# The rotary turn of a two-layer transformer's attention: rows swapped by on-chip transfers instead of by a matrix product

## Chip, cores and metric

The kernel runs on one core of one Trainium2 chip. The metric is the time of one execution on the device in microseconds (us); lower is better. A core has five engines that run side by side and meet through semaphores: TensorE (PE in the rows, its weight loads PEld), VectorE (DVE), ScalarE (ACT), GpSimd (POOL) and SyncE (SP, which here only issues transfers). Transfers between memories are issued on an engine's queue and carried out by 16 DMA engines beside the others.

## What is computed

The reference is a model of two layers on 512 latent tokens and 256 context tokens, model width 1024, all in f32. Each layer projects its normed input to the columns of four head groups: A (global attention), B (windowed attention), C (gated linear attention) and D (an mLSTM). It joins the four results, projects back and runs an MLP. The change is in groups A and B, where queries and keys of the latent tokens are normed per head of 64 and then turned:

```python
def apply_rope(x, cos, sin):
    x1, x2 = xf[..., 0::2], xf[..., 1::2]
    y = jnp.stack([x1 * c - x2 * s, x1 * s + x2 * c], axis=-1).reshape(x.shape)
...
    q = apply_rope(rms_norm(heads(z[0]), p['g_q_a']), cos, sin)
    k = apply_rope(rms_norm(heads(z[1]), p['g_k_a']), cos, sin)
```

So each feature of a head needs its neighbour's value as well: y = x * cos + swapped(x) * (signed) sin.

## The kernel before

Features lie on the 128 partitions and tokens along the free axis. Groups A and B have six such feature tiles `ft[0]` to `ft[5]` of 128 x 768 (512 latent tokens, then 256 context tokens): two of queries and one of keys for A, the same for B. Their gains are in `gqk`.

In each layer the input projection `in_proj` runs over 12 weight slots of 256 columns. A slot's f32 weights are split into a high part by ACT (`split_hi`, L1003) and a low part by POOL (L853), and PE multiplies three pairs of parts (L3021). The work of groups C, A and B is threaded into it: after each half of a projection group every engine runs one step q of its `gla_step(l, q)`, in the order of the program. The six feature tiles are prepared at q = 41 to 46, inside the last two slots (10 and 11; each has two groups of token tiles, which DVE copies out of PSUM as `ro`, L1853). With i = q - 41:

- ACT: `squares(l, i + 1)` (L1232) writes the squares of tile i + 1 to `rab`; then `roots(l, i)` turns the mean squares in PSUM into 1/rms by Ln (L1238) and Exp (L1241). `squares` of tile 3, 4 or 5 first waits until tile 0, 1 or 2 is finished (`qk_ready`), since it reuses that tile's buffer.
- PE: `turn(l, i)` (L2987) multiplies `ft[i]` by `gswap`, a 128 x 128 matrix that swaps neighbouring rows, negates one of each two and holds the gains; then `mean_squares(l, i)` (L2974, L2976) sums squares over each head.
- DVE: `turned(l, i)` makes rt = ft * gain * cos (L2078), st = product in PSUM * sin (L2081) and rt + st (L2082); then it makes `gswap` for tile i + 1 (L1936); then `normed(l, i - 1)` multiplies by 1/rms into `ft` (L2091 for latent tokens, L2093 for context tokens) and counts `qk_ready`.

At q = 44, 45 and 46 ACT and DVE also work on the gate of group C: a sigmoid of `ro` in three ACT instructions (L1120 to L1122) and a product on DVE (L1929). After the projection, `attention(l)` starts on PE (L3054) once all six tiles are finished.

Each engine runs its instructions strictly in the order of the program, so a wait holds up all that stands behind it on that engine. SP issues the weight loads, the others none.

## Time and profile before

| | |
|---|---|
| median of 3 runs | 1859.57 us (1857.29 to 1862.29) |
| profiled execution, its own time | 1855.7 us |
| span of that execution in the trace | 1853.7 us |
| busy: PE / DVE / ACT / POOL | 92% / 64% / 44% / 15% of the span |
| mean granted TensorE clock | 0.969 of full speed |
| tile preparation in the trace | 277 to 315 us (first layer), 1285 to 1317 us (second layer) |

The profiled execution is 3.9 us below the median of the runs. The span is the traced stretch from the first to the last instruction, 2.0 us less than the time of the same execution. Busy shares are means over a span with many stages; what a stage waits for is read from the rows of that stage.

### The profile page before, as it was taken

To read this page: it belongs to the slowest core of one execution; us is meant where nothing else is said; L and a number is where in the kernel's file an instruction comes from. 1 tells how busy PE (TensorE), PEld (TensorE's weight loads), DVE (VectorE), ACT (ScalarE), POOL (GpSimd) and SP (SyncE) were. 2 spreads that over 40 slices of the span, in tenths; PEclk is the share of its full clock that TensorE was granted. 3 is DMA by queue.
4 is the path that set the end of the run, shared out by engine and by line. 5 is a ranking of instruction groups with operands and counts; after the bars stand their busy time and mean duration, and the time that the engine had idled before them with its cause. 6 is when DMAs were issued, how large, how long until landed. Compare 5 with 4: busy or idle time off the path is not lost. (4 is left out here: it accounts for less than half of the span.)

```text
span 1853.7 us, 29004 instructions
## 1 busy us (share of the span) xinstructions
PE 1712.6 (92%) x11828; PEld 1511.4 (82%) x11828; DVE 1187.4 (64%) x1676; ACT 822.6 (44%) x1242; POOL 283.9 (15%) x220
## 2 busy tenths in 40 slices
PE   6999999889898999999999978899888979999998
PEld 4778897667777989999899958778677777989897
DVE  5374637666438796886987955654766484647472
ACT  5333315546218534535435463232655274536261
POOL 0233622202110000000000023462312200000000
PEclk9899999999998999999999989999999989999999
DMA  9441113000236447357176123121300246446341
GB/s 379 156 165 46 47 46 120 18 1 2 112 122 260 165 157 308 115 199 311 68 283 226 45 71 131 69 103 58 114 1 1 114 158 252 163 178 229 113 182 46
DMA packets 43518, 247.18 MB, mean 133 GB/s; under 512 B 5604, under 2 KB 7050, under 8 KB 24714
## 3 DMA queue, kind: packets, MB, share of 16 engines
q1 hardware_dynamic: 43402, 245.55, 35.8%
q8 instruction: 83, 1.36, 0.3%
q14 instruction: 33, 0.27, 0.0%
HBM read 218.79 MB, written 26.74 MB: 132 GB/s over the span
## 5 line engine op out<-in xcount | busy, mean ns | idle before, releaser
L3371 PE MATMUL ps<-op_hi,w_hi 128*128 128x384 f32 x896 | 307.3, 343 | 22.0 <-DVE xT L2546 9.2
L853 POOL TENSOR_TENSOR w_lo<-raw,w_hi 128x512 fp32r<-128x512 f32 x124 | 175.9, 1449 | 975.0 <-ACT w_hi L1003 952.4
L3371 PE MATMUL ps<-op_lo,w_hi 128*128 128x384 f32 x896 | 304.3, 340 | 0.0
L3371 PE MATMUL ps<-op_hi,w_lo 128*128 128x384 f32 x896 | 304.1, 339 | 0.0
L3371 PEld LDWEIGHTS ps<-op_hi,w_hi 128*128 128x128 f32 x896 | 170.8, 191 | 29.8 <-issue 27.0
L1489 ACT ACTIVATE w_hi<-raw 128x1024 fp32r<-128x1024 f32 x96 | 101.6, 1060 | 199.7 <-PE ps L3371 140.0
L3371 PEld LDWEIGHTS ps<-op_lo,w_hi 128*128 128x128 f32 x896 | 170.9, 191 | 0.0
L3371 PEld LDWEIGHTS ps<-op_hi,w_lo 128*128 128x128 f32 x896 | 170.8, 191 | 0.0
L1425 ACT ACTIVATE w_hi<-raw 128x1024 fp32r<-128x1024 f32 x80 | 82.4, 1054 | 148.5 <-PE ps L3334 127.0
L3021 PE MATMUL ps<-w_hi,h_hi 128*128 128x256 f32 x448 | 132.6, 296 | 5.3 <-POOL w_lo L853 5.3
L3293 PE MATMUL ps<-op_hi,w_hi 128*128 128x256 f32 x448 | 127.9, 286 | 8.7 <-DVE hid L2396 4.1
L2500 DVE TENSOR_TENSOR w_lo<-raw,w_hi 128x1024 fp32r<-128x1024 f32 x96 | 115.9, 1217 | 20.3 <-ACT w_hi L1489 20.1
L3293 PE MATMUL ps<-op_lo,w_hi 128*128 128x256 f32 x448 | 127.4, 284 | 0.0
L3293 PE MATMUL ps<-op_hi,w_lo 128*128 128x256 f32 x448 | 127.3, 284 | 0.0
L3021 PE MATMUL ps<-w_hi,h_lo 128*128 128x256 f32 x448 | 126.2, 282 | 0.0
L3021 PE MATMUL ps<-w_lo,h_hi 128*128 128x256 f32 x448 | 126.1, 281 | 0.0
L3334 PE MATMUL ps<-hid_hi,w_hi 128*128 128x512 f32 x256 | 102.5, 401 | 3.8 <-DVE hid_lo L2401 3.8
L2322 DVE TENSOR_TENSOR w_lo<-raw,w_hi 128x1024 fp32r<-128x1024 f32 x80 | 95.2, 1221 | 16.1 <-ACT w_hi L1425 16.1
L3334 PE MATMUL ps<-hid_hi,w_lo 128*128 128x512 f32 x256 | 101.9, 398 | 0.0
L3334 PE MATMUL ps<-hid_lo,w_hi 128*128 128x512 f32 x256 | 101.8, 398 | 0.0
L1301 ACT ACTIVATE prob<-ps,nb 128x768 f32<-128x768 f32 (+3 forms) x80 | 59.7, 749 | 79.8 <-DVE se L2120 43.0
L3293 PEld LDWEIGHTS ps<-op_hi,w_hi 128*128 128x128 f32 x448 | 86.1, 192 | 10.9 <-issue 10.4
(375 smaller groups left out, 3949.0 us busy)
## 6 DMA issues: line engine op xcount, KB each, us to landing
raw<-w_big SPq DMA_DIRECT2D x96, 1024.0 KB, 6.2
raw_m<-w_modl SPq DMA_DIRECT2D x21, 1024.0 KB, 6.2
op_hi<-op_cache SPq DMA_DIRECT2D x21, 768.0 KB, 4.7
op_lo<-op_cache SPq DMA_DIRECT2D x21, 768.0 KB, 6.2
raw<-w_modl SPq DMA_DIRECT2D x14, 1024.0 KB, 4.9
op_hi<-op_cache SPq DMA_DIRECT2D x21, 512.0 KB, 3.9
op_lo<-op_cache SPq DMA_DIRECT2D x21, 512.0 KB, 5.1
first_mod<-w_modl SPq DMA_DIRECT2D x8, 1024.0 KB, 20.9
```

The costliest lines, as they stand in the source:

```text
L853: ins = nc.gpsimd.tensor_tensor(w_lo[r][:, ks, :], raw[0][:, ks, :], w_hi[r][:, ks, :].bitcast(F32), ALU.subtract)
L1301: nc.scalar.activation(prob[u % 2][:, hb, 0:T - lo], bank(2 * hb, lo, T - lo), ACT.Exp, bias=nb[:, u % 2, hb:hb + 1], scale=1.0, accum_out ...
L1425: nc.scalar.activation(w_part1(w_hi[r], P_, c_), w_part1(raw_of1(P_), P_, c_), ACT.Copy).then_inc(sem("mw_hi"), 1)
L1489: nc.scalar.activation(chunk(w_hi[r], c_), src, ACT.Copy).then_inc(sem("mw_hi"), 1)
L2322: v.tensor_tensor(w_part1(w_lo[r], P_, c_), w_part1(raw_of1(P_), P_, c_), w_part1(w_hi[r], P_, c_).bitcast(F32), ALU.subtract).then_inc(se ...
L2500: v.tensor_tensor(chunk(w_lo[r], c_), src, chunk(w_hi[r], c_).bitcast(F32), ALU.subtract).then_inc(sem("mw_lo"), 1)
L3021: ins = mm(pair(g, (j - j0) * 256, 256), (h_hi, h_lo)[hl][:, k, cols(j)], w[:, k, :], start=(k == 0 and q == 0), stop=(k == KD - 1 and q = ...
L3293: ins = mm(bank(base + g, 0, HALF1), wide(w)[:, k, g * P:(g + 1) * P], ops[hl][:, k, :], start=(P_ in FRESH and k == 0 and x == 0), stop=( ...
L3334: ins = mm(bank(4 + g % 4), w[:, k, m * P:(m + 1) * P], (hid_hi1, hid_lo1)[hl][:, k, :], start=(k == 0 and x == 0), stop=(k == KD - 1 and ...
L3371: ins = mm(bank(base + g, 0, h), wide(w)[:, k, g * P:(g + 1) * P], ops[hl][:, k, 0:h], start=(p in FRESH and k == 0 and q == 0), stop=(k = ...
```

## The change

The product of PE with `gswap` is taken out, and with it `gswap` and the constant swap matrix. In its place ACT, in `squares`, issues two transfers from its own queue before it squares the tile: one copies the odd rows of `ft[i]` (64 partitions x 512 f32, 128 KB) to the even rows of `st[i % 3]`, the other the even rows to the odd ones. DVE then makes st = st * swapped gain * sin in one instruction, where the sign now lies in the constant `sin`. `st` has three buffers instead of two, and the swapped gains are four more columns per layer of the constants.

```diff
-    st = [place(f"st{i}", RX + 5 * TB + i * 2048, [SEQ]) for i in range(2)]
+    st = [place(f"st{i}", RX + 5 * TB + i * 2048, [SEQ]) for i in range(3)]
...
+    def swap_landed(l, i):
+
+        return slot_landed(3 + i % 3), 16 + 32 * (2 * l + i // 3 + 1)
...
                 if i >= 3:
                     act.wait_ge(sem("qk_ready"), 6 * l + i - 2)
+                for x in range(2):
+                    nc.scalar.dma_start(st[i % 3][x::2, :], ft[i][1 - x::2, 0:SEQ]).then_inc(swap_landed(l, i)[0], 16)
                 nc.scalar.activation(rab[i % 3][:, 0:n], ft[i][:, 0:n], ACT.Square).then_inc(sem("sqab_ready"), 1)
...
-                if -1 <= i < 5:
-                    v.tensor_scalar(gswap[:], swap, gqk[:, G_OF[i + 1]:G_OF[i + 1] + 1], None,
-                                    ALU.mult).then_inc(sem("gswap_ready"), 1)
...
+                s4 = lvec(l, LV_GSW, 4)
+                v.tensor_scalar(gqk_swap[:, 0:4:2], s4[:, 0:4:2], HD ** -0.5, None, ALU.mult)
+                step(v.tensor_copy(gqk_swap[:, 1:4:2], s4[:, 1:4:2]))
...
-                dve.wait_ge(sem("rot_done"), 6 * l + i + 1)
-                step(v.tensor_tensor(st[i % 2][:], bank(6 + i % 2), sin, ALU.mult))
-                v.tensor_tensor(rt[i % 3][:], rt[i % 3][:], st[i % 2][:], ALU.add).then_inc(sem("turned"), 1)
+                dve.wait_ge(*swap_landed(l, i))
+                step(v.scalar_tensor_tensor(st[i % 3][:], st[i % 3][:], gqk_swap[:, G_OF[i]:G_OF[i] + 1], sin,
+                                            ALU.mult, ALU.mult))
+                v.tensor_tensor(rt[i % 3][:], rt[i % 3][:], st[i % 3][:], ALU.add).then_inc(sem("turned"), 1)
...
-                    turn(l, q - PREP_AT)
                     mean_squares(l, q - PREP_AT)
...
-            def turn(l, i):
-
-                if i == 0:
-                    pe.wait_ge(sem("yc_ready"), TILES * l + n_q(l) // P)
-                if i >= 2:
-                    pe.wait_ge(sem("turned"), 6 * l + i - 1)
-                pe.wait_ge(sem("gswap_ready"), 6 * l + i + 1)
-                pe.wait_ge(sem("ft_ready"), FEATS * l + 8 + i)
-                mm(bank(6 + i % 2), gswap[:], ft[i][:, 0:SEQ], start=True, stop=True).then_inc(sem("rot_done"), 1)
```

What this does to the order is shown at three places of the second layer, where the bounds of the prediction lie. A row is an instruction: line, operation, output and inputs with their buffer numbers, shape, and the semaphores that it waits for. Line numbers differ between the two kernels.

TensorE at step i = 4, halfway through the last slot; before, then of the change:

```order
L3021 MATMUL ps<-w_hi1_53,h_hi_90 128x256
L3021 MATMUL ps<-w_hi1_53,h_lo_91 128x256
L3021 MATMUL ps<-w_lo1_55,h_hi_90 128x256
L2987 MATMUL ps<-ft4_129,gswap_175 128x512 [waits ft_ready,gswap_ready,turned]
L2974 MATMUL ps<-rab1_179,cst_58 128x512 [waits lnab_done,sqab_ready]
L3021 MATMUL ps<-w_hi1_53,h_hi_90 128x256 [waits vt_ready]
```

```order
L3017 MATMUL ps<-w_hi1_53,h_hi_91 128x256
L3017 MATMUL ps<-w_hi1_53,h_lo_92 128x256
L3017 MATMUL ps<-w_lo1_55,h_hi_91 128x256
L2980 MATMUL ps<-rab1_179,cst_58 128x512 [waits lnab_done,sqab_ready]
L3017 MATMUL ps<-w_hi1_53,h_hi_91 128x256 [waits vt_ready]
```

One product and the wait for `gswap_ready` and `turned` are gone; the wait for ACT's squares (`sqab_ready`) and Ln (`lnab_done`) stays.

ScalarE from the squares of tile 4 to those of tile 5; before, then of the change:

```order
L1122 ACTIVATE sig_r_139<-sig_r_139 128x768 [waits act_step]
L1232 ACTIVATE rab1_179<-ft4_129 128x512 [waits qk_ready,ft_ready]
L1238 ACTIVATE rab0_178<-ps,eps_77 128x512 [waits msab_ready]
L1241 ACTIVATE rab0_178<-rab0_178 128x512 [waits lnab_done]
L1120 ACTIVATE sig_r_139<-ro_141 128x256 [waits gate_part,vt_ready]
L1121 ACTIVATE sig_r_139<-sig_r_139 128x256 [waits act_step]
L1122 ACTIVATE sig_r_139<-sig_r_139 128x256 [waits act_step]
L1232 ACTIVATE rab2_180<-ft5_130 128x768 [waits qk_ready,ft_ready]
```

```order
L1126 ACTIVATE sig_r_140<-sig_r_140 128x768 [waits act_step]
L1237 DMA st1_185<-ft4_130 64x512 [waits qk_ready,ft_ready]
L1237 DMA st1_185<-ft4_130 64x512
L1238 ACTIVATE rab1_179<-ft4_130 128x512
L1244 ACTIVATE rab0_178<-ps,eps_77 128x512 [waits msab_ready]
L1247 ACTIVATE rab0_178<-rab0_178 128x512 [waits lnab_done]
L1124 ACTIVATE sig_r_140<-ro_142 128x256 [waits gate_part,vt_ready]
L1125 ACTIVATE sig_r_140<-sig_r_140 128x256 [waits act_step]
L1126 ACTIVATE sig_r_140<-sig_r_140 128x256 [waits act_step]
L1237 DMA st2_186<-ft5_131 64x512 [waits qk_ready,ft_ready]
L1237 DMA st2_186<-ft5_131 64x512
L1238 ACTIVATE rab2_180<-ft5_131 128x768
```

Two issues now stand ahead of each square, behind the same waits.

VectorE at steps 3 and 4; before, then of the change:

```order
L1929 TENSOR_TENSOR ro_141<-ro_141,sig_r_139 128x3x256 [waits sigmoid_ready]
L2078 SCALAR_TENSOR_TENSOR rt0_181<-ft3_128,gqk_80,cst_58 128x512 [waits qk_ready]
L2081 TENSOR_TENSOR st1_185<-ps,cst_58 128x512 [waits rot_done]
L2082 TENSOR_TENSOR rt0_181<-rt0_181,st1_185 128x512 [waits dve_step]
L1936 TENSOR_SCALAR gswap_175<-cst_58,gqk_80 128x128
L2091 TENSOR_TENSOR ft2_127<-rt2_183,rab2_180 128x512 [waits rab_ready,turned]
L2093 SCALAR_TENSOR_TENSOR ft2_127<-ft2_127,gqk_80,rab2_180 128x256
L1853 COPY ro_141<-ps 128x2x256 [waits big_done]
```

```order
L1935 TENSOR_TENSOR ro_142<-ro_142,sig_r_140 128x3x256 [waits sigmoid_ready]
L2084 SCALAR_TENSOR_TENSOR rt0_181<-ft3_129,gqk_80,cst_58 128x512 [waits qk_ready]
L2087 SCALAR_TENSOR_TENSOR st0_184<-st0_184,gqk_swap_81,cst_58 128x512 [waits slot_landed3]
L2089 TENSOR_TENSOR rt0_181<-rt0_181,st0_184 128x512 [waits dve_step]
L2098 TENSOR_TENSOR ft2_128<-rt2_183,rab2_180 128x512 [waits rab_ready,turned]
L2100 SCALAR_TENSOR_TENSOR ft2_128<-ft2_128,gqk_80,rab2_180 128x256
L1859 COPY ro_142<-ps 128x2x256 [waits big_done]
```

`gswap` is gone, `st` is read from SBUF instead of PSUM, and its wait is for the transfers instead of for PE.

## Rows read from the trace of the kernel before

**Rows 1.** The page: busy time, share of the span, instructions.

```profile
PE 1712.6 (92%) x11828; PEld 1511.4 (82%) x11828; DVE 1187.4 (64%) x1676; ACT 822.6 (44%) x1242; POOL 283.9 (15%) x220
```

**Rows 2.** Windows (PE, PEld, DVE, ACT, POOL busy; clock; DMA): second layer, step 3.

```profile
1299.30:1305.50 6.20, 4.73 (x30) 3.57 (x29) 5.12 (x7) 4.76 (x9) 4.09 (x3) 1.00 0.20 32
```

**Rows 3.** Timeline of PE: start, us, instruction, [idle before <-releaser].

```profile
277.38 1.02 PE L2987 MATMUL ps<-ft,gswap 128*128 128x512 f32 x2
278.24 1.02 PE L2974 MATMUL ps<-rab,cst 128*128 128x512 f32 x2
...
1305.57 1.10 PE L2987 MATMUL ps<-ft,gswap 128*128 128x512 f32 x2 [1.54 <-DVE rt L2082]
...
1311.05 1.02 PE L2974 MATMUL ps<-rab,cst 128*128 128x512 f32 x2
...
1317.11 0.48 PE L3054 MATMUL ps<-ft,ft 64*128 64x256 f32 x1 [1.78 <-DVE ft L2093]
```

**Rows 4.** Groups of instructions by line: busy, mean ns | idle before.

```profile
L2081 DVE TENSOR_TENSOR st<-ps,cst 128x512 f32<-128x512 f32 x12 | 8.2, 684 | 4.0 <-PE ps L2987 4.0
```

**Rows 5.** Timeline of DVE, second layer.

```profile
1297.19 1.33 DVE L1936 TENSOR_SCALAR gswap<-cst,gqk 128x128 f32<-128x128 f32 x1
1298.44 1.79 DVE L2091 TENSOR_TENSOR ft<-rt,rab 128x512 f32<-128x512 f32 x1
1301.27 0.96 DVE L1929 TENSOR_TENSOR ro<-ro,sig_r 128x768 f32<-128x768 f32 x1 [1.04 <-ACT sig_r L1122]
...
1305.19 0.28 DVE L1936 TENSOR_SCALAR gswap<-cst,gqk 128x128 f32<-128x128 f32 x1
1305.38 0.68 DVE L2091 TENSOR_TENSOR ft<-rt,rab 128x512 f32<-128x512 f32 x1
1305.98 0.48 DVE L2093 SCALAR_TENSOR_TENSOR ft<-ft,gqk,rab 128x256 f32<-128x256 f32 x1
...
1310.10 0.74 DVE L2078 SCALAR_TENSOR_TENSOR rt<-ft,gqk,cst 128x512 f32<-128x512 f32 x1
1311.25 0.69 DVE L2081 TENSOR_TENSOR st<-ps,cst 128x512 f32<-128x512 f32 x1 [0.41 <-PE ps L2987]
...
1312.59 0.68 DVE L2091 TENSOR_TENSOR ft<-rt,rab 128x512 f32<-128x512 f32 x1
1315.37 0.69 DVE L1853 COPY ro<-ps 128x512 f32<-128x512 f32 x1 [2.10 <-PE ps L3021]
```

**Rows 6.** Timeline of ACT, second layer.

```profile
1294.66 1.91 ACT L1003 ACTIVATE w_hi<-raw 128x2048 fp32r<-128x2048 f32 x1 [1.50 <-PE ps L3021]
...
1306.55 0.84 ACT L1232 ACTIVATE rab<-ft 128x768 f32<-128x768 f32 x1 [2.34 <-DVE ft L2093]
```

**Rows 7.** Timeline of POOL, second layer.

```profile
1296.65 6.74 POOL L853 TENSOR_TENSOR w_lo<-raw,w_hi 128x512 fp32r<-128x512 f32 x4 [13.12 <-ACT w_hi L1003]
```

**Rows 8.** Timeline of SP's queue: start and us of an issue.

```profile
5.68 6.70 SPq L617 DMA_DIRECT2D first_mod<-w_modl  x8
...
1507.56 0.32 SPq L668 DMA_DIRECT2D op_cache<-op_hi  x1
1507.92 0.43 SPq L668 DMA_DIRECT2D op_cache<-op_lo  x1
```

**Rows 9.** Transfers by line: KB each, median us to landing.

```profile
first_mod<-w_modl SPq DMA_DIRECT2D x8, 1024.0 KB, 20.9
...
op_cache<-op_hi SPq DMA_DIRECT2D x7, 512.0 KB, 2.9
...
wg<-gla_gate SPq DMA_DIRECT2D x2, 128.0 KB, 7.0
```

**Rows 10.** Timeline of DVE, first layer.

```profile
303.15 1.22 DVE L1853 COPY ro<-ps 128x1024 f32<-128x1024 f32 x1 [3.37 <-PE ps L3021]
...
310.94 0.48 DVE L2093 SCALAR_TENSOR_TENSOR ft<-ft,gqk,rab 128x256 f32<-128x256 f32 x1
313.11 0.69 DVE L1853 COPY ro<-ps 128x512 f32<-128x512 f32 x1 [1.70 <-PE ps L3021]
```

More of the change, by code:

```diff
@@ L81 @@
 LEVELS = (64, 32, 16, 8, 4, 2, 1)
-C_IDENT, C_BLOCK, C_SWAP = 0, P, 2 * P
-C_COS = 3 * P
+C_IDENT, C_BLOCK = 0, P
+C_COS = 2 * P
 C_SIN = C_COS + SEQ
@@ L102 @@
 LV_BG = 69
-LV = 71
+LV_GSW = 71
+LV = 75
 V_ALL = V_L + LV
@@ L179, in build @@
     gqk = keep("gqk", [4])
+    gqk_swap = keep("gqk_swap", [4])
     se = keep("se", [2, 4])
@@ L190, in build @@
     block = cst[:, C_BLOCK:C_BLOCK + P]
-    swap = cst[:, C_SWAP:C_SWAP + P]
     cos = cst[:, C_COS:C_COS + SEQ]
@@ L271, in build @@
     h_mlps, op_his, op_los = (h_mlp, h_mlp1), (op_hi, op_hi1), (op_lo, op_lo1)
-    gswap = place("gswap", mod_acc_at, [P])
     ms_c = place("ms_c", mod_acc_at + 512, [TILES * 4])
@@ L2069, in gains @@
                 v.tensor_scalar(gqk[:, 0:4:2], g4[:, 0:4:2], HD ** -0.5, None, ALU.mult)
-                step(v.tensor_copy(gqk[:, 1:4:2], g4[:, 1:4:2]))
+                v.tensor_copy(gqk[:, 1:4:2], g4[:, 1:4:2])
+                s4 = lvec(l, LV_GSW, 4)
+                v.tensor_scalar(gqk_swap[:, 0:4:2], s4[:, 0:4:2], HD ** -0.5, None, ALU.mult)
+                step(v.tensor_copy(gqk_swap[:, 1:4:2], s4[:, 1:4:2]))
                 v.tensor_scalar(nsink[:], rowc[:, 0:4], -1.0, None, ALU.mult)
@@ L3531, in _constants @@
     c[:, C_BLOCK:C_BLOCK + P] = (p[:, None] // HD == p[None, :] // HD)
-    sw = np.zeros((P, P), np.float32)
-    e = np.arange(0, P, 2)
-    sw[e + 1, e] = -1.0
-    sw[e, e + 1] = 1.0
-    c[:, C_SWAP:C_SWAP + P] = sw
     t = np.arange(SEQ)
@@ L3544, in _constants @@
     c[:, C_COS:C_COS + SEQ] = np.cos(ang).T[idx]
-    c[:, C_SIN:C_SIN + SEQ] = np.sin(ang).T[idx]
+    c[:, C_SIN:C_SIN + SEQ] = np.where(p % 2 == 0, -1, 1)[:, None] * np.sin(ang).T[idx]
     for d in range(2):
@@ L3588 @@
         vrows.append(a["b_gla_gate"][l])
+        vrows += [np.tile(a[n][l].reshape(-1, 2)[:, ::-1].reshape(-1), 2)[None] for n in ("g_q_a", "g_k_a", "g_q_b", "g_k_b")]
         g = np.zeros((P, 2, P), np.float32)
```

## Prediction

> **What bounds the kernel now.** I read the page first. PE is busy for 92% of the span, DVE for 64%, ACT for 44% [rows 1]. That is a mean over many stages, so the next view is the timeline of the stage that the change touches: the six tile preparations at the end of each layer's projection, in us from the span's start.
>
> On PE's timeline [rows 3] the reader is to see that PE works through this stage almost without a pause. A turn and the mean squares behind it stand between two runs of projection products. The turn is two passes; from its start to that of the mean squares 277.38 to 278.24, 0.86 us, go by. PE pauses at two kinds of place. One is in the second layer, 1.54 us ahead of the turn at 1305.57. The row names DVE's sum `rt`; by the order of the program the wait that opens last is that for `gswap`, which DVE made at 1305.19 to 1305.47 [rows 5]. The other is the start of attention, 1.78 us behind the last DVE product `ft`, at 1317.11 in the second layer and likewise in the first. In the window of that first pause PE is at a clock of 1.00 [rows 2], so durations from here can be moved about in this stage as they are.
>
> The other engines have room, but not much. DVE idles 1.70 us and 2.10 us ahead of the last copy `ro` of each layer [rows 5, 10]: this is what DVE may come late by before it holds up attention. ACT waits 2.34 us for `ft` before the squares of tile 5 in the second layer [rows 6]: that wait ends by DVE, not by PE.
>
> **What the change removes.** Twelve turns of 0.86 us, six in each layer, go from an engine that has no other pause here: 6 x 0.86 = 5.2 us a layer. In the second layer the pause of 1.54 us for `gswap` goes too. If nothing else came late, the first layer would gain 5.2 us and the second 6.7 us, 11.9 us in all. DVE loses a `gswap` of about 0.2 us from start to start (1305.19 to 1305.38) per tile.
>
> **What it adds.** DVE's `st` becomes an instruction of the form of L2078, at its undisturbed 0.74 us against 0.68 us, the mean of L2081 [rows 4, 5], so I count 0.06 us more per tile; slowed instances are dealt with below. The other additions to DVE, two small instructions per layer ahead of the stage, lie in its idle time there. The smaller array of constants, loaded at the very start, I count at nothing; it could only help.
>
> ACT issues 24 transfers. No row shows ACT issuing one; the nearest rows are SP's. There the first of a pair takes 0.32 us and the second starts 0.36 us after the first and takes 0.43 us [rows 8]: 0.79 us a pair. The upper bound is the eight issues in the crowded start, 6.70 / 8 = 0.84 us each, 1.7 us a pair. The lower bound is nothing: where the waits are open, the issue can go ahead while ACT's previous instruction still runs; the split ahead of tile 3's pair, for one, lasts 1.91 us [rows 6]. I take nothing where the wait is already open, and 0.79 us where the wait opens last.
>
> A transfer moves 128 KB. The nearest rows for landing are a store of 512 KB from SBUF at 2.9 us and a load of 128 KB in a queue behind others at 7.0 us [rows 9]. I take 2.9 us, since nothing stands ahead of these in ACT's queue, and 3.3 us from the first issue until both have landed (the second starts 0.36 us later). Who needs it, and when? The shortest stretch between the squares of a tile and its `st` is that of tile 5 in the second layer: the squares start at 1306.55 [rows 6] and `st` at 1311.25 [rows 5], 4.7 us later. In the shortened stage I get 3.8 us for it (below). So 3.3 us is hidden everywhere, by DVE's work on other tiles; without that cover it would cost 3.3 us a tile.
>
> **The sum, first layer.** Between the copies of slot 11's two groups DVE works from 303.15 to 310.94 + 0.48 = 311.42, 8.27 us [rows 10]; without one `gswap` and with two `st` that becomes 8.27 - 0.2 + 0.1 = 8.2 us. The copies wait for PE and stand 313.11 - 303.15 = 9.96 us apart; without two turns that is 8.2 us. The slack goes whole, and the two just meet. I take 0.3 us for what sticks out: gain 5.2 - 0.3 = 4.9 us.
>
> **The sum, second layer.** Here a chain through ACT and DVE becomes the bound. ACT's split at 1294.66 starts when PE has ended slot 10's last group [rows 6]; two turns less bring this 1.7 us forward. Behind it stand without a gap: squares, roots, the sigmoid, DVE's product L1929, which already waits 1.04 us for that sigmoid [rows 5], the turn of tile 3, and `normed` of tile 2, ending at 1305.98 + 0.48 = 1306.46. This chain has no turn of PE in it. So the end of `normed` moves only to 1306.46 - 1.7 - 0.2 = 1304.6. Only then may ACT issue tile 5's transfers (0.79 us) and square it (0.84 us): ready at 1306.2. PE would come to tile 5's mean squares, now at 1311.05 [rows 3], at 1311.05 - 6.7 = 1304.4. It waits 1.8 us, a new wait: 6.7 - 1.8 = 4.9 us. Queued behind it are those mean squares and the last half of the projection, and attention waits for both.
>
> DVE: from the end of `normed` of tile 2 to that of tile 4, 12.59 + 0.68 = 1313.27, 6.8 us passed, of which 0.41 us was a wait for a turn and 0.2 us `gswap`. With 0.1 us more for two `st` it takes 6.3 us, up to 1310.9. The last copy waits for PE at 1315.37 [rows 5] and could start at 1315.37 - 4.9 = 1310.5. It starts 0.4 us late: gain 4.5 us. Tile 5's transfers, issued at 1304.6, are needed at about 1308.4 (1304.6 + copy 0.6, tile 4's turn 2.1, `normed` 0.6, L1929 0.4, L2078 0.7 less overlaps): the 3.8 us above.
>
> The sum is 4.9 + 4.5 = 9.4 us. What follows attention waits for its own predecessors, not for a clock, so I carry the gain to the end: 1855.7 - 9.4 = 1846.3 for the profiled execution, and, as this stands 3.9 us below the median, **1859.6 - 9.4 = 1850.2 us** for the median of runs.
>
> **The rivals.** (1) *All hidden*: `normed` and the sigmoid shift with PE after all, gain 11.9 us, 1847.7. Against it stands the wait for the sigmoid [rows 5].
>
> (2) *The issues lie on ACT's path every time*, for instance because ACT's queue takes them only when the previous instruction is done. In the second layer the pairs for tiles 3 and 4 then lengthen the chain above, by 2 x 0.79 to 2 x 1.7 us: gain 7.8 down to 6.0 us, 1851.8 to 1853.6.
>
> (3) *The new `st` is slowed by POOL.* While POOL makes a low part, 1296.65 to 1303.39 [rows 7], DVE's `gswap` takes 1.33 instead of 0.28 us and a product of two SBUF tiles 1.79 instead of 0.68 us [rows 5]; up to 1.1 us each. Before, `st` read PSUM and SBUF; now it reads two SBUF tiles, so those of tiles 2 and 3 can be caught, on the chain above in the second layer: gain 9.4 - 2.2 = 7.2 us, 1852.4. I leave it out of the sum because POOL's window moves forward with the split and as many DVE instructions as before fall into it. The Trainium skill, page "SBUF — State Buffer", section "Who interferes with whom", says it as a rule: a DVE instruction with two SBUF inputs contends with a GpSimd instruction that reads SBUF. By that rule the new form is a loss wherever POOL runs; the trace agrees for the product at 1.79 us, and not for L1929, which took 0.96 us inside the same window.
>
> (4) *The transfers land late.* At 7.0 us [rows 9] tile 5 of the second layer waits 3.2 us, the others hardly: gain 6.2 us, 1853.4. Each further us costs both layers at several tiles. At about 10 us the gain is gone, within 0.3%.
>
> (5) *Slower*: a landing like that of the first weight loads, 20.9 us [rows 9]. Tiles 3 to 5 may be sent only when tiles 0 to 2 are finished, so each layer has two such waits in a row, of which some 7 us each are covered: 2 x 2 x 14 = 56 us lost against 11.9 us saved, 1904. It decides from some 11 us on. For it speaks only that a transfer's place among the 16 DMA engines isn't ours to choose; against it, that these are moved by little other traffic at the time (DMA share 0.20 [rows 2]).
>
> **How the numbers follow.** The forecast, with gains of 7.5 to 10.5 us, gets 0.48; rival 1 0.10; rivals 2, 3 and the mild case of 4, with 5.6 to 7.5 us, 0.12; a gain or loss under 5.6 us, by 4 at 8 to 11 us or by several small delays, 0.22; rival 5, 0.08. A measurement of this kernel can tell about 0.3%, 5.6 us, from no change. Faster is then 0.48 + 0.10 + 0.12 = 0.70, same 0.22, slower 0.08. The likeliest case's own range is 1849 to 1852. For 8 in 10 the range runs from rival 1 less a us of scatter, 1846.5, to no change at 1860: it leaves out rival 5 and the tails.
>
> **What would show it.** Right: no L2987 on PE; PE's steps 0.86 us closer; in the second layer a PE wait of 1 to 2.5 us for ACT's squares of tile 5; DVE's last copy `ro` without idle time ahead of it; no DVE wait for the transfers. Wrong: DVE idle ahead of `st` with a transfer as releaser (4, 5), squares that start 0.8 us behind an ACT instruction that ended with their waits open (2), `st` at 1.8 us (3), or attention starting earlier by 9 us in sum while the end does not move.

## Result and profile after

The changed kernel takes 1843.51 us (median of 8 runs, 1840.94 to 1847.28) against 1858.47 us (8 runs, 1851.84 to 1862.29): a ratio of 0.9923, interval 0.9907 to 0.9939. That is 15 us; the forecast was 9.4 us, and even rival 1, with everything hidden, gave only 11.9 us. The time lies below the range. In a second measurement on another chip the same kernel had 1846.17 us against 1855.71, ratio 0.994 (0.9923 to 0.9957), 9.5 us; the two intervals overlap. The profiled execution took 1847.24 us.

The page, busy time and DMA queues; it answers to [rows 1]:

```profile
PE 1701.3 (92%) x11804; PEld 1508.5 (82%) x11804; DVE 1184.3 (64%) x1668; ACT 822.8 (45%) x1242; POOL 283.8 (15%) x220
...
q10 hardware_dynamic: 1920, 3.15, 0.5%
```

24 products fewer on TensorE, and a new queue, ScalarE's. Next the timeline of PE; the stage of the first layer and, from 1296.20 on, that of the second (rows 3 in the changed kernel):

```profile
277.86 1.02 PE L2980 MATMUL ps<-rab,cst 128*128 128x512 f32 x2
...
309.79 0.48 PE L3050 MATMUL ps<-ft,ft 64*128 64x256 f32 x1 [1.78 <-DVE ft L2100]
...
1296.20 1.10 PE L2980 MATMUL ps<-rab,cst 128*128 128x512 f32 x2 [0.70 <-ACT rab L1244]
1302.71 2.05 PE L2980 MATMUL ps<-rab,cst 128*128 128x512 f32 x2 [2.68 <-ACT rab L1244]
...
1311.75 0.48 PE L3050 MATMUL ps<-ft,ft 64*128 64x256 f32 x1 [1.78 <-DVE ft L2100]
```

In the first layer the stage, from the first swap or mean squares to attention, lasted 314.85 - 277.38 = 37.47 us before [rows 3] and now 309.79 - 277.86 = 31.93 us. The rows of the kernel before at which attention begins in the first layer and the stage in the second, beside [rows 3]:

```profile
314.85 0.48 PE L3054 MATMUL ps<-ft,ft 64*128 64x256 f32 x1 [1.78 <-DVE ft L2093]
...
1285.37 1.02 PE L2987 MATMUL ps<-ft,gswap 128*128 128x512 f32 x2
```

In the second layer the wait for `gswap` is gone and two waits for ScalarE's squares have come, 0.70 us for tile 4 and 2.68 us for tile 5; the pair of mean squares behind the second takes 2.05 us instead of 1.02. The windows say why: in this execution the clock fell behind that wait (columns as in [rows 2]).

```profile
1295.00:1300.00 5.00, 4.30 (x31) 3.49 (x29) 4.97 (x7) 2.83 (x6) 1.61 (x1) 1.00 0.59 196
1300.00:1305.00 5.00, 2.32 (x5) 1.19 (x5) 4.93 (x9) 2.05 (x3) 0.00 (x0) 0.71 0.28 108
1305.00:1310.00 5.00, 4.97 (x26) 4.68 (x24) 0.78 (x2) 1.74 (x2) 0.00 (x0) 0.61 0.00 0
```

0.71 and 0.61 are means of 2.4 and 1.2 GHz within the window. In the second profile of the same kernel (after_again, below) the same wait, 2.72 us, was followed by a clock of 1.00. Its timeline of PE, and its windows (PE busy; clock; DMA):

```profile
1287.15 1.02 PE L2980 MATMUL ps<-rab,cst 128*128 128x512 f32 x2
...
1309.58 1.10 PE L2980 MATMUL ps<-rab,cst 128*128 128x512 f32 x2 [2.72 <-ACT rab L1244]
...
1315.71 0.48 PE L3050 MATMUL ps<-ft,ft 64*128 64x256 f32 x1 [1.78 <-DVE ft L2100]
```

```profile
1305.00:1310.00 5.00, 2.28 (x18) 1.00 0.59 238
1310.00:1315.00 5.00, 3.94 (x28) 1.00 0.02 3
```

There the stage lasted 1315.71 - 1287.15 = 28.56 us, against 1317.11 - 1285.37 = 31.74 us before. So I read the second layer's stage from that one: 3.2 us gained. It is the better case. Eight profiles show this order of work with three buffers for the squares (this one, after_again, and the six kernels below that only move tiles in it). In five of them the clock fell to 1.2 GHz about the end of this wait, and the stage took 30.0 to 31.4 us; in the other three it took 28.6 to 28.7 us. In the five profiles of the kernel before and of the kernels made from it the clock stayed at 2.4 GHz through the stage.

The timeline of ACT, second layer (to [rows 6]), with the issues as rows of ACT's queue (ACTq):

```profile
1293.68 1.12 ACTq L1237 DMA_DIRECT2D st<-ft  x2
1294.85 0.63 ACT L1238 ACTIVATE rab<-ft 128x512 f32<-128x512 f32 x1 [0.38 <-issue]
...
1299.63 1.47 ACTq L1237 DMA_DIRECT2D st<-ft  x2
1301.15 0.84 ACT L1238 ACTIVATE rab<-ft 128x768 f32<-128x768 f32 x1 [3.23 <-issue]
```

A pair of issues takes 1.12 us where its wait was open, and then begins beside the activation before it, of which 0.38 us stick out for this tile 4 (ACT idle ahead of the square: nothing for tile 3, 0.33 to 0.90 us for the others); for tile 5, whose wait opens last, the pair takes 1.47 us, all on the path. The transfers by line (to [rows 9]), and VectorE's timeline at tile 5 (to [rows 5]):

```profile
st<-ft ACTq DMA_DIRECT2D x24, 128.0 KB, 2.1
```

```profile
1303.05 0.74 DVE L2084 SCALAR_TENSOR_TENSOR rt<-ft,gqk,cst 128x512 f32<-128x512 f32 x1
1303.71 0.74 DVE L2087 SCALAR_TENSOR_TENSOR st<-st,gqk_swap,cst 128x512 f32<-128x512 f32 x1
1304.49 0.69 DVE L2089 TENSOR_TENSOR rt<-rt,st 128x512 f32<-128x512 f32 x1
```

They land after 2.1 us in the median and 4.9 us at most, and no `st` has idle time ahead of it, in either layer: the transfers are hidden, as forecast.

The stages together gained 5.5 + 3.2 = 8.7 us, at full clock. The rest of the 15 us is elsewhere. Followed along VectorE's rows, the changed kernel wins time in stretches that the change doesn't touch, above all in the second layer's MLP, at full clock in both. VectorE's sum there follows every group of 24 products of 128x512; its rows in the kernel before (a repeat) and in the changed one (a repeat):

```profile
1644.39 0.75 DVE L2407 SCALAR_TENSOR_TENSOR xT<-ps,modall,xT 128x512 f32<-128x512 f32 x1 [2.09 <-PE ps L3334]
1649.99 0.75 DVE L2407 SCALAR_TENSOR_TENSOR xT<-ps,modall,xT 128x512 f32<-128x512 f32 x1 [4.85 <-PE ps L3334]
```

```profile
1641.08 0.75 DVE L2414 SCALAR_TENSOR_TENSOR xT<-ps,modall,xT 128x512 f32<-128x512 f32 x1 [1.98 <-PE ps L3330]
1646.58 0.75 DVE L2414 SCALAR_TENSOR_TENSOR xT<-ps,modall,xT 128x512 f32<-128x512 f32 x1 [4.74 <-PE ps L3330]
```

5.60 us a group before, 5.50 us after: 233 and 229 ns a product, of the same instruction on the same shape. The change doesn't touch these products, but it moves their operands: the array of constants is 512 bytes smaller per partition, two small tiles grow by 32 bytes each and one of 32 bytes is new, and all large tiles of activations, laid behind them, lie 416 bytes lower. The experiments follow both tracks: the addresses, and the new wait.

### The profile page after: what moved, and what is told of

The parts are those of the page before. It is cut to its first block and busy times, and to the rows that moved or that the text cites. A ratio compares the mean times of both kernels' runs of the same rounds, so it can differ in the third digit from the quotient of the medians.

```text
span 1845.3 us, 28960 instructions
## 1 busy us (share of the span) xinstructions
PE 1701.3 (92%) x11804; PEld 1508.5 (82%) x11804; DVE 1184.3 (64%) x1668; ACT 822.8 (45%) x1242; POOL 283.8 (15%) x220
## 5 line engine op out<-in xcount | busy, mean ns | idle before, releaser
L3367 PE MATMUL ps<-op_hi,w_hi 128*128 128x384 f32 x896 | 307.2, 343 | 21.7 <-DVE xT L2553 9.1
L3367 PE MATMUL ps<-op_lo,w_hi 128*128 128x384 f32 x896 | 304.0, 339 | 0.0
L3367 PE MATMUL ps<-op_hi,w_lo 128*128 128x384 f32 x896 | 304.0, 339 | 0.0
L3367 PEld LDWEIGHTS ps<-op_hi,w_hi 128*128 128x128 f32 x896 | 170.7, 191 | 29.4 <-issue 26.7
L3367 PEld LDWEIGHTS ps<-op_lo,w_hi 128*128 128x128 f32 x896 | 171.0, 191 | 0.0
L3367 PEld LDWEIGHTS ps<-op_hi,w_lo 128*128 128x128 f32 x896 | 170.7, 191 | 0.0
L3017 PE MATMUL ps<-w_hi,h_hi 128*128 128x256 f32 x448 | 133.0, 297 | 5.7 <-POOL w_lo L857 5.7
L3289 PE MATMUL ps<-op_hi,w_hi 128*128 128x256 f32 x448 | 127.4, 284 | 8.5 <-DVE hid L2403 4.1
L3289 PE MATMUL ps<-op_hi,w_lo 128*128 128x256 f32 x448 | 126.9, 283 | 0.0
L3289 PE MATMUL ps<-op_lo,w_hi 128*128 128x256 f32 x448 | 126.9, 283 | 0.0
L3017 PE MATMUL ps<-w_hi,h_lo 128*128 128x256 f32 x448 | 126.6, 283 | 0.0
L3017 PE MATMUL ps<-w_lo,h_hi 128*128 128x256 f32 x448 | 126.5, 282 | 0.0
L3330 PE MATMUL ps<-hid_hi,w_hi 128*128 128x512 f32 x256 | 102.4, 400 | 3.9 <-DVE hid_lo L2408 3.9
L3330 PE MATMUL ps<-hid_hi,w_lo 128*128 128x512 f32 x256 | 101.1, 395 | 0.0
L3330 PE MATMUL ps<-hid_lo,w_hi 128*128 128x512 f32 x256 | 100.9, 394 | 0.0
L3289 PEld LDWEIGHTS ps<-op_hi,w_hi 128*128 128x128 f32 x448 | 85.9, 192 | 10.4 <-issue 10.3
```

The lines of the kernel that those rows point to most:

```text
L3017: ins = mm(pair(g, (j - j0) * 256, 256), (h_hi, h_lo)[hl][:, k, cols(j)], w[:, k, :], start=(k == 0 and q == 0), stop=(k == KD - 1 and q = ...
L3289: ins = mm(bank(base + g, 0, HALF1), wide(w)[:, k, g * P:(g + 1) * P], ops[hl][:, k, :], start=(P_ in FRESH and k == 0 and x == 0), stop=( ...
L3330: ins = mm(bank(4 + g % 4), w[:, k, m * P:(m + 1) * P], (hid_hi1, hid_lo1)[hl][:, k, :], start=(k == 0 and x == 0), stop=(k == KD - 1 and ...
L3367: ins = mm(bank(base + g, 0, h), wide(w)[:, k, g * P:(g + 1) * P], ops[hl][:, k, 0:h], start=(p in FRESH and k == 0 and q == 0), stop=(k = ...
```

## Experiments

Each ratio is to the kernel before on the same chip.

**Addresses.** Two repeats and two shifts, side by side. before_again is the kernel before, unchanged: 

> The kernel before, unchanged, for a second trace and more timed runs. Theory A (the stage gained what its trace shows, some 8 to 9 us, and the other 6 us of the measured 15 us come from a profiled execution of the kernel before that was quick by chance): the median stays near 1858 us, and the time of a single execution scatters by 5 us or more together with its mean granted clock. Theory B (the rest comes from the shift of the large tiles by 416 bytes): says nothing of this run but that its MLP products in the second layer keep the pace of 5.59 us for 24.

Measured: 1856.38 us, ratio 1.0003 (0.999 to 1.0017), and 5.60 us for 24 products.

after_again is the changed kernel, unchanged: 

> The changed kernel, unchanged, for a second trace. Theory A: median near 1843 us; where the execution is quicker than the first profiled one, the low-clock stretch behind TensorE's wait for ScalarE in the second layer's preparation (1303 to 1322 us there) is shorter or missing, worth up to 6 us. Theory B: the pace of 5.52 us for 24 products in the second layer's MLP comes back in this trace.

Measured: 1846.17 us, ratio 0.994 (0.9923 to 0.9957). The pace comes back, at 5.50 us for 24, as theory B has it. Theory A is right in part: on this chip the kernel before is 2.8 us quicker than in the first measurement (1855.71 us against 1858.47) and the changed kernel 2.7 us slower, so 5.4 of the first 15 us do not come again.

before_shift is the kernel before with 32 bytes of padding ahead of the large tiles:

```diff
     col = keep("col", [TILES, 2, 4, 4])
+    pad = keep("pad", [8])
```

> The kernel before with 32 unused bytes per partition ahead of the large tiles, so that they lie at the same place within 64 bytes as in the changed kernel. Theory B: 3 to 6 us faster than the kernel before, with the MLP products of the second layer at 5.52 us for 24. Theory A: within 2 us of the kernel before.

Measured: 1856.38 us, ratio 0.9997 (0.9984 to 1.0009); products of 512 columns ran faster and those of 256 slower (table below). So the theory fails in this form: the same place within 64 bytes brings neither the changed kernel's pace nor its time.

after_unshift is the changed kernel with 416 bytes at the same place:

```diff
     col = keep("col", [TILES, 2, 4, 4])
+    pad = keep("pad", [104])
```

> The changed kernel with 416 unused bytes per partition ahead of the large tiles, which puts them exactly where they lay before the change. Theory B: 3 to 6 us slower than the changed kernel, the MLP products at 5.59 us for 24 again. Theory A: within 2 us of the changed kernel, near 1843 us.

Measured: 1852.73 us, ratio 0.9977 (0.9965 to 0.9988): with its large tiles where they were before, the changed kernel loses 6.6 us, and the pace of its products is that of the kernel before.

**The new wait.** square_first puts the square ahead of the issues, in the changed kernel:

```diff
+                nc.scalar.activation(rab[i % 3][:, 0:n], ft[i][:, 0:n], ACT.Square).then_inc(sem("sqab_ready"), 1)
                 for x in range(2):
                     nc.scalar.dma_start(st[i % 3][x::2, :], ft[i][1 - x::2, 0:SEQ]).then_inc(swap_landed(l, i)[0], 16)
-                nc.scalar.activation(rab[i % 3][:, 0:n], ft[i][:, 0:n], ACT.Square).then_inc(sem("sqab_ready"), 1)
```

> The changed kernel with ScalarE's square of a tile issued ahead of the two transfers instead of behind them. Theory (the issues stand on ScalarE's path where its wait opens last): the pair took 1.12 to 1.47 us there, so TensorE's wait of 2.68 us for the squares of tile 5 in the second layer becomes 1.1 to 1.6 us, its wait of 0.70 us for tile 4 goes, and attention in the second layer starts 1 to 2 us earlier against the start of the stage; the time is 1 to 2.5 us under the changed kernel's 1846.2 (more if the low clock behind that wait goes too). Rival (what is late is VectorE's product of tile 2, the issue only runs beside it): the wait stays at 2.2 us or more and the time at 1846. Second rival: the transfers now start 0.85 us later and VectorE waits for them ahead of st in tile 5: up to 1 us of idle time there.

Measured: 1843.66 us, ratio 0.9937 (0.9916 to 0.9957). PE's timeline:

```profile
1300.37 1.10 PE L2980 MATMUL ps<-rab,cst 128*128 128x512 f32 x2 [0.21 <-ACT rab L1244]
1306.65 1.10 PE L2980 MATMUL ps<-rab,cst 128*128 128x512 f32 x2 [2.46 <-ACT rab L1244]
```

The wait for tile 4 goes, that for tile 5 falls by only 0.26 us: nearer to the first rival. The order of issue and square matters less than when VectorE ends the product of tile 2, on which both wait. The second rival falls: no `st` has idle time ahead of it. The stage takes 27.73 us instead of 28.56; the time is not to be told from the changed kernel's.

rab4 gives the squares four buffers and lets them, and the transfers, wait accordingly (each `rab[i % 3]` becomes `rab[i % 4]`, and `rt` and `st` lie one tile further up):

```diff
-    rab = [place(f"rab{i}", RX + i * TB, [T]) for i in range(3)]
+    rab = [place(f"rab{i}", RX + i * TB, [T]) for i in range(4)]
...
+                if i >= 4:
+                    act.wait_ge(sem("qk_ready"), 6 * l + i - 3)
                 if i >= 3:
-                    act.wait_ge(sem("qk_ready"), 6 * l + i - 2)
+                    act.wait_ge(sem("turned"), 6 * l + i - 2)
```

> The changed kernel with four buffers for ScalarE's squares instead of three, so that the square of tile 5 needs only the turn of tile 2 and the finished tile 1, no longer the finished tile 2. Theory (TensorE's wait for tile 5 comes from the buffer's release by VectorE): the wait of 2.68 us falls under 0.5 us, the granted clock stays at 1.00 from 1300 to 1320 us, and attention of the second layer starts 1 to 3 us earlier against the start of the stage; time 1842 to 1845. Rival (VectorE's chain is the bound of the stage in any case): TensorE's wait goes, but attention starts within 0.5 us of where it did, and the time is 1846.

Measured: 1846.39 us, ratio 0.9941 (0.9925 to 0.9958). PE's timeline, then VectorE's last instruction ahead of attention and GpSimd's low part beside it:

```profile
1303.62 1.10 PE L2982 MATMUL ps<-rab,cst 128*128 128x512 f32 x2 [0.29 <-ACT rab L1246]
...
1311.70 0.79 PE L3052 MATMUL ps<-ft,ft 64*128 64x256 f32 x1 [3.73 <-DVE ft L2102]
```

```profile
1310.16 1.48 DVE L2102 SCALAR_TENSOR_TENSOR ft<-ft,gqk,rab 128x256 f32<-128x256 f32 x1
```

```profile
1310.06 5.15 POOL L857 TENSOR_TENSOR w_lo<-raw,w_hi 128x512 fp32r<-128x512 f32 x4 [10.19 <-ACT w_hi L1007]
```

TensorE's wait for tile 5 falls from 2.7 to 0.29 us, so it did come from the buffer; but the wait turns up again ahead of attention, 3.73 instead of 1.78 us, ended by VectorE. The stage takes 28.11 us. The rival is right: VectorE's chain is the next bound, 0.4 us behind. Of the 3.73 us, 1.0 us is its last instruction, which runs beside GpSimd's next low part here and takes 1.48 instead of 0.48 us. The clock did not stay at 1.00 as the theory had it: it fell to 1.2 GHz during the wait ahead of attention.

gswap2 gives the kernel before a second `gswap`, which VectorE makes ahead of `turned(l, i)` instead of behind it:

```diff
+    gswaps = [gswap, place("gswap1", RX + 5 * TB + 4096, [P])]
...
+                if -1 <= i < 5:
+                    v.tensor_scalar(gswaps[(i + 1) % 2][:], swap, gqk[:, G_OF[i + 1]:G_OF[i + 1] + 1], None,
+                                    ALU.mult).then_inc(sem("gswap_ready"), 1)
                 if 0 <= i < 6:
                     turned(l, i)
-                if -1 <= i < 5:
-                    v.tensor_scalar(gswap[:], swap, gqk[:, G_OF[i + 1]:G_OF[i + 1] + 1], None,
-                                    ALU.mult).then_inc(sem("gswap_ready"), 1)
...
-                mm(bank(6 + i % 2), gswap[:], ft[i][:, 0:SEQ], start=True, stop=True).then_inc(sem("rot_done"), 1)
+                mm(bank(6 + i % 2), gswaps[i % 2][:], ft[i][:, 0:SEQ], start=True, stop=True).then_inc(sem("rot_done"), 1)
```

> The kernel before with two buffers for the scaled swap matrix, each made a tile ahead, so that no product waits for it. Theory (the pause of 1.54 us in the second layer was for that matrix): the pause goes, attention of the second layer starts 1.0 to 1.6 us earlier against the start of the stage, nothing changes in the first layer; time 1855 (1.0 to 1.6 us under the kernel before, less than a measurement tells). Rival (the pause was for the turned buffer, as the row names it): it stays at 1.5 us and the time is the same.

Measured: 1854.08 us, ratio 0.9987 (0.9975 to 0.9998). The pause of 1.54 us [rows 3] is gone, and the second layer's stage takes 29.94 us instead of 31.74. So it was for `gswap`, not for the buffer that the row names, and of the 3.2 us that the change gains in this stage 1.8 could be had without it.

no_transfers leaves out the transfers of the changed kernel, and so the swap of the rows:

```diff
-                for x in range(2):
-                    nc.scalar.dma_start(st[i % 3][x::2, :], ft[i][1 - x::2, 0:SEQ]).then_inc(swap_landed(l, i)[0], 16)
...
-                dve.wait_ge(*swap_landed(l, i))
-                step(v.scalar_tensor_tensor(st[i % 3][:], st[i % 3][:], gqk_swap[:, G_OF[i]:G_OF[i] + 1], sin,
+                step(v.scalar_tensor_tensor(st[i % 3][:], ft[i][:, 0:SEQ], gqk_swap[:, G_OF[i]:G_OF[i] + 1], sin,
```

> The changed kernel without the 24 transfers and the waits for them: VectorE's st reads the tile itself, so the swap of neighbouring rows is left out. Theory (the transfers' landing is hidden, only their issue on ScalarE costs): TensorE's wait of 2.68 us in the second layer falls to 1.1 to 1.6 us, the first layer's stage ends within 0.7 us of the changed kernel's, and the time is 1 to 2.5 us under 1846.2. Rival (the transfers also cost by contention for SBUF or the DMA engines): instructions of VectorE and TensorE in both stages become shorter, and the time falls by 4 us or more.

Measured: 1843.13 us, ratio 0.9922 (0.9904 to 0.9939). The waits fall to 0.21 and 1.58 us, the stage to 27.11 us; the first layer's takes 31.92 us, as with transfers (31.93). So the transfers cost 28.56 - 27.11 = 1.45 us in the second layer, through the waits that their issue lengthens, and nothing in the first; no sign of contention. The time, 3.0 us below after_again's, is not to be told from the changed kernel's.

**Which addresses.** before_at_after moves four small tiles of the kernel before, 416 bytes together, behind the large ones:

```diff
-    p_before = keep("p_before", [P], BF16)
...
-    se = keep("se", [2, 4])
-    es = keep("es", [2, 4])
...
-    dcb = keep("dcb", [4, TILES])
...
     END = RV + 6 * 260 * 4 + 6 * 256 * 4 + 6 * 512 * 4
...
+    cur[0] = END
+    p_before = keep("p_before", [P], BF16)
+    se = keep("se", [2, 4])
+    es = keep("es", [2, 4])
+    dcb = keep("dcb", [4, TILES])
```

> The kernel before, with four small tiles (416 bytes together) placed behind the large ones instead of ahead of them, so that all large tiles of activations lie at the very addresses that they have in the changed kernel; no instruction is added, removed or moved. Theory (a part of the gain comes from where the tiles lie, whatever the kernel): TensorE's products run at the changed kernel's pace, start to start at full granted clock 229 to 230 ns instead of 233.3 for 512 columns and 115 instead of 117 for the projection's 256 columns, and the time falls by what the changed kernel lost when its tiles were put back, 1852.7 against 1846.2, so 5 to 8 us: about 1849. Rival (the pace belongs to the changed kernel's order of work): 233.3 and 117 ns, and the time of the kernel before, 1855.8.

Measured: 1854.19 us, ratio 0.9974 (0.9959 to 0.999). The pace is the changed kernel's, form by form (table), and the work (span times mean granted clock, as in the table) falls by 6.7 us; the time falls by 1.9 us in the medians and 3.9 us in the mean spans, since the mean clock fell as well. The theory holds for the pace and half for the time.

after_pad32 is the changed kernel with `keep("pad", [8])` where after_unshift has its 416 bytes; after_pad64 and after_pad96 have 16 and 24 elements there.

> The changed kernel with 32 bytes of padding ahead of the large tiles, which then lie 384 bytes below those of before (a multiple of 128) instead of 416. Theory (the pace goes with the address within 64 or 128 bytes): the pace of before comes back, 233.3 ns, 118.3 and 117 ns, and the time is that of the changed kernel with its tiles at the addresses of before, 1851 to 1854. Rival (the pace goes with which tiles lie how far apart or in which large block): 229 ns and 115 ns stay, time 1844 to 1847.

Measured: 1859.56 us, ratio 1.0011 (0.9993 to 1.0028). With 32 bytes of padding the changed kernel is no faster than the one before. But the pace is not that of before: 384 columns take 176.7 ns, which no run had shown. The slower time comes out, the period of 128 does not, and the rival's pace does not either.

after_pad64: 

> The changed kernel with 64 bytes of padding ahead of the large tiles. Theory 128 (the pace goes with the address within 128 bytes): the tiles then lie as in the kernel before with 32 bytes of padding, so 227 ns for 512 columns, 120 ns for the MLP's 256 columns, 119.7 ns for the projection's; against the changed kernel 1,056 products of 512 columns gain 2 ns each and 2,688 of 256 columns lose 2.3 to 4.7 ns, so 7 us more: 1851 to 1854. Theory 64 (only the address within 64 bytes counts): the changed kernel's own pace of 229, 117.7 and 115 ns, and 1844 to 1847.

Measured: 1855.78 us, ratio 0.9985 (0.9968 to 1.0001); 232.4, 119.0 and 118.9 ns. That is neither theory's pace, and neither theory's time.

best is the attempt at a better version, rab4 with VectorE's product with the sigmoid behind the turn:

```diff
-                    dve.wait_ge(sem("sigmoid_ready"), 2 * l + c_ + 1)
-                    v.tensor_tensor(half, half, sig_r[:, 0:nt, :], ALU.mult).then_inc(sem("gate_part"), 1)
...
                 if 0 <= i < 6:
                     turned(l, i)
+                if q in (44, 46):
+                    dve.wait_ge(sem("sigmoid_ready"), 2 * l + c_ + 1)
+                    v.tensor_tensor(half, half, sig_r[:, 0:nt, :], ALU.mult).then_inc(sem("gate_part"), 1)
```

> The changed kernel with four buffers for ScalarE's squares and VectorE's product with the sigmoid put behind the turn of the tile instead of ahead of it. With four buffers alone TensorE waited no longer for the squares of tile 5, but attention waited 3.73 us for VectorE, which had stood idle 2.24 us ahead of that product. Theory (VectorE's chain is what is late): that idle time goes, the wait ahead of attention is about 1.8 us as in the kernel before, and the second layer's stage, from the mean squares of tile 0 to attention, takes 25.5 to 27 us instead of 28.1 to 28.6; time 1843 to 1845. Rival (ScalarE's chain takes its place, or GpSimd's low part slows the moved turn): 28 us, 1846.

Measured: 1843.77 us, ratio 0.993 (0.9907 to 0.9953), not to be told from the changed kernel. VectorE's timeline:

```profile
1296.25 1.77 DVE L2087 SCALAR_TENSOR_TENSOR rt<-ft,gqk,cst 128x512 f32<-128x512 f32 x1
1297.95 1.78 DVE L2090 SCALAR_TENSOR_TENSOR st<-st,gqk_swap,cst 128x512 f32<-128x512 f32 x1
1299.76 1.64 DVE L2092 TENSOR_TENSOR rt<-rt,st 128x512 f32<-128x512 f32 x1
1301.33 0.94 DVE L1943 TENSOR_TENSOR ro<-ro,sig_r 128x768 f32<-128x768 f32 x1
```

GpSimd's low part at that time:

```profile
1293.94 6.92 POOL L857 TENSOR_TENSOR w_lo<-raw,w_hi 128x512 fp32r<-128x512 f32 x4 [11.25 <-ACT w_hi L1007]
```

The idle time ahead of the sigmoid's product goes, but the three instructions of the turn that now fill it begin beside GpSimd's low part and take 1.64 to 1.78 us instead of 0.69 to 0.74, 3.0 us more. TensorE's wait ahead of attention is 1.78 us, as the theory has it, but it waits 1.86 us for the squares of tile 5 again, and the stage takes 27.82 us: the rival. By the Trainium skill, page "SBUF — State Buffer", section "Who interferes with whom", a VectorE instruction with two inputs from SBUF contends with a GpSimd instruction that reads SBUF. The three rows of the turn agree; the product with the sigmoid does not, which took 0.97 us inside GpSimd's stretch in the changed kernel.

after_all32 and after_w32 have 32 bytes of padding ahead of all tiles; after_w32 has `se`, 32 bytes, behind the large ones too, so that these stay:

```diff
+    keep("pad", [8])
     RX = cur[0]
```

after_all32: 

> The changed kernel with 32 bytes of padding ahead of all its tiles, so that weights, constants and activations move together and their distances stay. Theory (the distance between what TensorE reads as weights and as moving data decides the pace): the changed kernel's pace of 229, 117.7 and 115 ns, and its time, 1843 to 1847. Rival (the address of the activations by itself decides): the pace of the changed kernel with 32 bytes of padding ahead of the activations alone, 233.4 ns for 512 columns, 176.7 ns for 384, 120 and 118.3 ns for 256, and 1855 to 1861.

Measured: 1843.12 us, ratio 0.9932 (0.9912 to 0.9951), the changed kernel's time and pace.

after_w32: 

> The changed kernel with weights, constants and all small tiles 32 bytes further up, and the activations where the changed kernel has them. Theory (distance): the pace changes in some of the forms, by 1 to 4 ns, as it did whenever the activations were moved against the weights; time 1847 to 1860. Rival (address of the activations): 229, 117.7 and 115 ns, and 1843 to 1847.

Measured: 1851.73 us, ratio 0.9978 (0.9966 to 0.9991). VectorE's rows in the second layer's MLP, first of after_all32, then of after_w32:

```profile
1636.82 0.75 DVE L2415 SCALAR_TENSOR_TENSOR xT<-ps,modall,xT 128x512 f32<-128x512 f32 x1 [1.98 <-PE ps L3331]
1642.32 0.75 DVE L2415 SCALAR_TENSOR_TENSOR xT<-ps,modall,xT 128x512 f32<-128x512 f32 x1 [4.74 <-PE ps L3331]
```

```profile
1643.99 0.75 DVE L2416 SCALAR_TENSOR_TENSOR xT<-ps,modall,xT 128x512 f32<-128x512 f32 x1 [2.09 <-PE ps L3332]
1649.59 0.75 DVE L2416 SCALAR_TENSOR_TENSOR xT<-ps,modall,xT 128x512 f32<-128x512 f32 x1 [4.85 <-PE ps L3332]
```

5.50 against 5.60 us a group. With everything 32 bytes up, nothing changes. With the weights, constants and most small tiles 32 bytes up and the activations left, the pace is lost. So the address of the activations by itself does not decide; the distance between them and what moved does. Of what moved, the small tiles are hardly the cause: in before_at_after most of them lie 96 to 512 bytes higher than in the changed kernel, and the pace is the same.

after_pad96: 

> The changed kernel with 96 bytes of padding ahead of the activations. Without padding 512 columns took 229 to 230 ns, with 32 bytes 233.4, with 64 bytes 232.4; the projection's 256 columns 115.0, 118.3 and 118.9 ns. Theory (32-byte steps alternate in some form): nearer to the pace without padding, 230 ns and 116 ns, 1846 to 1850. Rival (the address of no padding is the odd one): 232 to 233.5 ns and 118 to 119 ns, 1853 to 1860.

Measured: 1853.41 us, ratio 0.999 (0.9978 to 1.0002); 234.3 and 119.8 ns, the slowest seen for these forms: nearest to the rival, a little beyond its pace. The 384 columns, which neither named, are back at 173.5 ns.

**The pace in all of them.** Mean ns from start to start of neighbouring products of one form, in the profile of each kernel at full clock (lines of the changed kernel; 512 columns means L3330; L2851 with `yT` goes with it). "Distance" is how far the activations lie from weights and constants, against the kernel before, in bytes. "Products give" is the sum of the differences from after_unshift (from before_again for kernels of the old order), each times its number of products (1,344, 2,688, 1,344 and 768 + 288); "work" is span times mean granted clock, the mean over the runs, in us at full clock.

| kernel | distance | 256, projection L3017 | 384, MLP L3367 | 256, MLP L3289 | 512, MLP L3330 | products give | work | span | mean clock |
|---|---|---|---|---|---|---|---|---|---|
| before_again | 0 | 117.2 | 173.5 | 118.3 | 233.3 | | 1794.9 | 1854.7 | 0.968 |
| before_at_after | -416 | 115.0 | 173.4 | 117.7 | 230.2 | -7.4 | 1788.9 | 1851.4 | 0.966 |
| before_shift | +32 | 119.7 | 173.6 | 120.0 | 227.1 | -0.6 | 1792.4 | 1853.8 | 0.967 |
| after_unshift | 0 | 116.9 | 173.5 | 118.3 | 233.3 | | 1786.3 | 1850.1 | 0.966 |
| after_again | -416 | 114.9 | 173.4 | 117.5 | 229.0 | -8.6 | 1778.6 | 1843.7 | 0.965 |
| after_pad32 | -384 | 118.3 | 176.7 | 120.0 | 233.4 | +12.8 | 1799.6 | 1857.4 | 0.969 |
| after_pad64 | -352 | 118.9 | 175.9 | 119.0 | 232.4 | +9.3 | 1794.1 | 1853.2 | 0.968 |
| after_pad96 | -320 | 119.8 | 173.5 | 118.2 | 234.3 | +4.7 | 1788.7 | 1851.8 | 0.966 |
| after_all32 | -416 | 114.9 | 173.4 | 116.1 | 230.1 | -9.5 | 1779.6 | 1841.3 | 0.967 |
| after_w32 | -448 | 118.3 | 174.6 | 117.0 | 233.3 | +3.0 | 1785.8 | 1849.5 | 0.966 |

Repeats of one layout tell the scatter: at a distance of -416 a mean differs by up to 1.6 ns between profiles (the MLP's 256 columns), so smaller differences in the table say nothing by themselves. The column of the products and the differences in work agree to 4 us: -6.0, -2.5, -7.7, +13.3, +7.8, +2.4, -6.7 and -0.5 us. Where tiles lie is worth up to 21 us of work between two layouts of the changed kernel, more than the change itself.

## Why the prediction was wrong

**What the change removes: right.** The twelve turns and the wait for `gswap` are gone. In the first layer the stage is 37.47 - 31.93 = 5.5 us shorter, of which 0.4 us comes from the addresses (before_at_after: 37.07 us); 4.9 was forecast.

**Issues and landing: mechanism right, sizes off.** A pair costs 1.12 to 1.5 us against 0.79 (bounds 0 and 1.7); SP's issues were too cheap a model. It hides beside a running activation as assumed, but 0.4 us stick out for tile 4, where I took nothing. The landing, 2.1 us in the median against 2.9, is hidden everywhere; rivals 4 and 5 fall. The margin is smaller than the median says: one pair of the first layer had landed 5.4 us behind its first issue, against 3.3 us assumed, and its `st` came 2.0 us later. Rival 3 did not come true in the changed kernel (each `st` takes 0.74 us), but its mechanism is real: in best the slowed `st` took 1.78 us.

**The second layer: mechanism right, 1.3 us too much.** The new wait for tile 5 is there, 2.7 us instead of 1.8, and one of 0.7 us for tile 4 beside it: 6.7 - 3.4 = 3.3 us against a forecast of 4.5. VectorE's last copy is not late, as I had it; TensorE is later still (1.36 us of idle time ahead of the copy in the repeat). Rival 2 put a price of its own on the pairs of tiles 3 and 4; what stuck out is half of that for tile 4 and nothing for tile 3.

So the stages gained 5.5 + 3.2 = 8.7 us, 8.1 us of it by the edits (37.07 - 31.91 and 31.52 - 28.56, before_at_after against after_again, at the same addresses), against 9.4.

**The step that failed** is the sentence "The smaller array of constants, loaded at the very start, I count at nothing; it could only help." What its load is worth no run separates, but its size decides where every large tile behind it lies. With both orders of work at both distances, in us of work: the edits alone -9.2 (1795.5, the mean of 29 runs of the kernel before on that chip, to 1786.3), the addresses alone -6.7 (1795.6 beside it to 1788.9), both -16.9. The edits are what I forecast, and 6.7 to 7.7 us come on top that no step of the prediction held. That it helped was luck: with 32 bytes more the same change would have measured as nothing, 1859.56 us.

**The second step that failed** is the end of the sum, "What follows attention waits for its own predecessors, not for a clock, so I carry the gain to the end". Of the 16.9 us only 10.5 reach the mean span (1854.2 to 1843.7), since the mean granted clock falls from 0.968 to 0.965: 58.7 us are lost to the low clock before and 65.1 after. It is so with the edits alone (0.966) and with the addresses alone (0.966), and in the table less work mostly goes with a lower clock. One place is the new wait for tile 5, about whose end the clock fell in five of eight profiles, where the sum took the clock of 1.00 from the rows before. The second layer's stage then took 1.5 to 2.9 us more than in after_again (30.0 to 31.4 against 28.6). What brings the clock down more often in the rest no run here tells.

That the second measurement, 9.5 us, is so near the forecast is chance: 6.7 to 7.7 us that I did not count came in, and 6.4 us went to the clock. The first, 15.0 us, lost less in the changed kernel (63.6 us to the low clock, mean span 1842.0); the other half of the difference is the slower kernel before, 1858.47 us, and no run here shows why it was slower.

## What to carry to other kernels

Before costing an edit at nothing, look at what it does to the layout: any tile that changes size moves all that are laid behind it, and here this was worth nearly as much as the edit. When a result is better than the ceiling of the mechanism, compare the pace of untouched instructions in both traces, then put the tiles back with padding: one run tells the layout from the change. A wait that is taken from one engine is found at the next one in the row (ScalarE's squares, then VectorE, then GpSimd's port); here each step gave less than 1 us.

## What was unexpected of the hardware

Products of one shape, at full granted clock, take 227 to 234 ns (512 columns), 173.4 to 176.7 (384) and 115 to 120 (256), by the distance between activations and the tiles that TensorE reads with them; 32 bytes are enough (229 to 233 ns), forms differ in which distance suits them, and no period of 64 or 128 bytes shows. The Trainium skill, page "SBUF — State Buffer", section "Who interferes with whom", gives TensorE two read ports, for moving data and weights, independent of each other. Taken as a rule for addresses, of which that section says nothing, the distance between the two would not matter; after_all32 and after_w32 measured otherwise. The mechanism stays open.

A pair of SBUF transfers of 128 KB each, issued by ScalarE, takes 1.12 us of its queue beside a running activation; each lands 2.1 us behind its issue in the median, 5.0 us at most in two profiles.
